# A decoder step on one core: the last twelve convolution taps split by columns, and the first eight heads reordered

**Profile.** One profiled execution on the slowest core, in us unless ns is written; L12 is line 12 of the kernel. 1 busy time (PEld: TensorE's weight loads), 2 busy tenths in 40 slices (PEclk: granted clock), 3 DMA queues, 4 the chain that ended last, 5 costly groups with the idle time before them and its releaser, 6 DMA issues.

```text
span 1534.8 us, 30527 instructions
## 1 busy us (share of the span) xinstructions
PE 1451.2 (95%) x10161; PEld 1337.3 (87%) x10161; DVE 1192.2 (78%) x2244; ACT 668.4 (44%) x1261; POOL 802.2 (52%) x920
## 2 busy tenths in 40 slices
PE   4999998899996888999999999999998999999999
PEld 4998776646874778899998999999998999999999
DVE  6799989999997786643587777678889776777775
ACT  4200147856445565642244434443444434444432
POOL 3633211050257852136266675776668766766673
PEclk9999999989996899999999999999999999999999
DMA  7303100120135433143023223333223333332222
GB/s 221 90 28 100 47 28 15 28 77 21 57 114 160 124 100 101 56 154 101 1 69 111 82 89 96 103 101 98 90 83 98 98 117 111 99 105 89 82 82 72
DMA packets 96769, 134.23 MB, mean 87 GB/s; under 512 B 15169, under 2 KB 51265, under 8 KB 96543
## 3 DMA queue, kind: packets, MB, share of 16 engines
q1 hardware_dynamic: 95154, 132.35, 27.3%
q10 hardware_dynamic: 1525, 0.73, 0.2%
HBM read 120.78 MB, written 12.63 MB: 87 GB/s over the span
## 4 chain that ended last, share of the span: by engine, by line
PE 60%; POOL 16%; issue 14%; DVE 6%; ACT 4%; DMA 0%; POOLq 0%; DVEq 0%; ACTq 0%
PE ps L1182 16%; PE ps L1183 16%; PE ps L1184 16%; POOL w_lo L1143 14%; PE ps L1510 3%; PE ps L1498 2%; PE ps L1433 1%; ACT rl L1932 1%; PE ps L1444 1%; PE ps L1482 1%; PE ps L1483 1%; DVE y L2483 1%; PE ps L1588 1%; DVE acc L2545 1%; PE ps L1632 1%
## 5 line engine op out<-in xcount | busy, mean ns | idle before, releaser
L1182 PE MATMUL ps<-hi_t,w_hi 128*128 128x272 f32 (+4 forms) x1672 | 497.2, 297 | 3.0 <-POOL w_lo L1143 2.5
L1183 PE MATMUL ps<-lo_t,w_hi 128*128 128x272 f32 (+4 forms) x1672 | 495.3, 296 | 0.0
L1184 PE MATMUL ps<-hi_t,w_lo 128*128 128x272 f32 (+4 forms) x1672 | 495.3, 296 | 0.0
L1182 PEld LDWEIGHTS ps<-hi_t,w_hi 128*128 128x128 f32 (+1 forms) x1672 | 314.6, 188 | 5.1 <-POOL w_lo L1143 3.0
L1183 PEld LDWEIGHTS ps<-lo_t,w_hi 128*128 128x128 f32 (+1 forms) x1672 | 314.4, 188 | 0.7
L1184 PEld LDWEIGHTS ps<-hi_t,w_lo 128*128 128x128 f32 (+1 forms) x1672 | 314.3, 188 | 0.6
L1143 POOL TENSOR_TENSOR w_lo<-w_raw,w_hi 128x256 fp32r<-128x256 f32 x264 | 201.4, 785 | 151.4 <-ACT w_hi L2214 150.1
L1143 POOL TENSOR_TENSOR w_lo<-raw_up,w_hi 128x256 fp32r<-128x256 f32 x264 | 217.2, 845 | 112.2 <-ACT w_hi L2214 112.0
L1182 PE MATMUL ps<-f_hi,w_hi 128*128 128x272 f32 x704 | 206.2, 293 | 7.9 <-DVE x L3093 7.1
L1183 PE MATMUL ps<-f_lo,w_hi 128*128 128x272 f32 x704 | 203.4, 289 | 0.0
L1184 PE MATMUL ps<-f_hi,w_lo 128*128 128x272 f32 x704 | 202.8, 288 | 0.0
(11 more groups left out here) (367 smaller groups left out, 2818.2 us busy)
## 6 DMA issues: line engine op xcount, KB each, us to landing
raw_up<-in_w_up SPq DMA_DIRECT2D x88, 256.0 KB, 2.9
w_raw<-in_w_gate SPq DMA_DIRECT2D x88, 256.0 KB, 2.7
w_f<-in_w_down SPq DMA_DIRECT2D x88, 256.0 KB, 2.8
w_raw<-in_w_in SPq DMA_DIRECT2D x16, 512.0 KB, 3.6
kt_b<-in_cache_kt SPq DMA_DIRECT2D x48, 128.0 KB, 2.4
v_b<-in_cache_v SPq DMA_DIRECT2D x48, 128.0 KB, 2.4
x<-in_x_t SPq DMA_DIRECT2D x8, 544.0 KB, 7.9
w_raw<-in_w_u SPq DMA_DIRECT2D x8, 512.0 KB, 3.8
```

The lines of the kernel that those rows point to most:

```text
L1182: pe.matmul(out, a_hi, b_hi, start=first, stop=False)
L1183: pe.matmul(out, a_hi, b_lo, start=False, stop=False)
L1184: return pe.matmul(out, a_lo, b_hi, start=False, stop=last)
```

**Timings so far.**

- median of 3 runs: 1533.8 us (1526.94 to 1534.15)
- the profiled execution, its own time: 1536.58 us
- its span in the trace: 1534.8 us
- mean granted TensorE clock: 0.979 of full speed
- busy: TensorE / VectorE / ScalarE / GpSimd: 1451.2 / 1192.2 / 668.4 / 802.2 us
- a load of 128 KB of cached keys, issue to landing, median: 2.4 us

**Task.**

```python
h = rms_norm(x, norm_g)
u_val, u_gate, q, k, v, qi, ki, wi = split(h @ w_in)
u = u_val * sigmoid(u_gate)                        # 512 channels
q, k = rope(rms_norm(q)), rope(rms_norm(k))        # 8 query heads, 4 key heads, 64 wide
y = depthwise_conv(concat([past_u, u]), dw_w) + dw_b          # width 31
y = silu(layer_norm(y, ln_g, ln_b))                # over the channels
score = sum_h wi * relu(qi . ki)                   # indexer, 16 heads
keep = top_k(score, 256)
attn = softmax(q . k[keep] / 8) @ v[keep]          # samples: paged cache of 1024 keys + 8 new
x = x + concat([y, attn]) @ w_out
x = x + (silu(rms_norm(x) @ w_gate) * (rms_norm(x) @ w_up)) @ w_down
```

**Change tried.** The last 12 taps (`HALVED`) in the order run over the first 384 columns only, as before in the fill up to head 44; their other 640 columns run in `later_columns`, at the heads of `REST_HEADS`, 45 to 53. What waited for all taps and needs these columns (the loads of `late_k`, the column sums of the second block) now waits for the 12 later instructions too; the first block's sums wait as before. `TILE_TAPS` deals the 38 taps out anew: 4, 5, 5, 6, 8, 10 over the tiles 0 to 5, those of tile 0 all at head 7 instead of heads 2 to 6. In the first eight heads the rotation of the last prompt query tile goes ahead of that of the sample queries (steps 3 to 1), ScalarE takes the sample queries one step sooner, VectorE lays them into `q_blk` at head 4 instead of 6, and GpSimd clears `q_blk` instead of VectorE.

```diff
-TILE_TAPS = (4, 7, 6, 7, 8, 6)
+TILE_TAPS = (4, 5, 5, 6, 8, 10)
+HALVED = 12
+REST_HEADS = (45, 46, 47, 49, 50, 51, 52, 53)
+def rotated(o):
+    return {LATE_QUERY: NT, LATE_QUERY + 1: NT - 1}.get(o, o + 1)
+FIRST_HALVED = CT * W - HALVED
...
                     if pr == NS // 2 - 1:
-                        sp.wait_ge(tap_done, CT * W)
+                        sp.wait_ge(tap_done, CT * W + HALVED)
...
             pool.wait_ge(q_zero, 4)
+            pool.memset(q_blk[:, :, :, :], 0.0).then_inc(q_zero, 1)
             query_inverses(LATE_QUERY + 1)
...
                 elif k == 1:
+                    pool.wait_ge(tap_done, CT * W + HALVED)
                     pool.wait_ge(var_mm, 1)
...
+                if n == 3:
+                    take_queries(SAMPLE)
                 if n in SAMPLE_AT:
...
-                if n == 4:
-                    take_queries(SAMPLE)
...
+                    if q >= FIRST_HALVED:
+                        up, yp = up[:, 0:BLOCKS[0][1]], yp[:, 0:BLOCKS[0][1]]
...
+            def later_columns(q):
+                ct, j = TAP_ORDER[q]
+                a = BLOCKS[0][1]
+                before = TAP_AT[ct, j - 1]
+                if before >= FIRST_HALVED:
+                    dve.wait_ge(tap_done, CT * W + before - FIRST_HALVED + 1)
+                else:
+                    dve.wait_ge(tap_done, before + 1)
+                dve.scalar_tensor_tensor(y[:, ct, a:S], u_a[ct - LATE][:, j + a:j + S],
+                                         kf[:, K_CW + ct * W + j:K_CW + ct * W + j + 1], y[:, ct, a:S],
+                                         ALU.mult, ALU.add).then_inc(tap_done, 1)
...
-            open_heads = [n for n in range(2, CONV_HEADS) if n % NH != LOWS_AT[n // NH] or n // NH == 5]
+            open_heads = [n for n in range(NH - 1, CONV_HEADS) if n == NH - 1 or n % NH != LOWS_AT[n // NH] or n // NH == 5]
...
             def sample_queries():
-                link(dve.memset(q_blk[:, :, :, :], 0.0))
+                dve.wait_ge(q_zero, 5)
                 dve.wait_ge(qt_ready, QUERY_ORDER.index(SAMPLE) + 1)
...
+                if n in REST_HEADS:
+                    place = REST_HEADS.index(n)
+                    for q in range(HALVED * place // len(REST_HEADS), HALVED * (place + 1) // len(REST_HEADS)):
+                        later_columns(FIRST_HALVED + q)
...
                 if n == 0:
                     query_squares(LATE_QUERY)
                 if n == 1:
+                    query_squares(LATE_QUERY + 1)
+                    query_rotation(LATE_QUERY + 1)
                     new_query_norm()
...
-                if n == 3:
-                    query_squares(LATE_QUERY + 1)
-                    query_rotation(LATE_QUERY + 1)
-                if n == 6:
+                if n == 4:
                     sample_queries()
```

More of the change, by code:

```diff
@@ L1258, in query_transposes @@
                 if i in IN_PLACE:
-                    pe.wait_ge(q_ready, NORMS.index(i) + 1)
+                    pe.wait_ge(q_ready, rotated(NORMS.index(i)))
                     source = query_tile(NORMS.index(i))[0]
@@ L2026, in store_query @@
             def store_query(o):
-                act.wait_ge(q_ready, o + 1)
+                act.wait_ge(q_ready, rotated(o))
                 act.dma_start(q_scr[NORMS[o], 0:rows_of(NORMS[o]), :], query_tile(o)[0]).then_inc(q_out[o % 3], 16)
@@ L2721, in query_rotation @@
                 t = NORMS[o]
-                if o > 0:
-                    dve.wait_ge(q_ready, o)
+                if rotated(o) > 1:
+                    dve.wait_ge(q_ready, rotated(o) - 1)
                 rope_tile(query_tile(o)[0].rearrange("p (h d) -> p h d", d=HD), t, NH).then_inc(q_ready, 1)
```

**Estimate beforehand.** In attention, the engine handing the next head its scores last was taken as the bound, VectorE in part, with TensorE nearly full beside it. Terms 3 + 5 - 1 - 6 gave 1 us gained: 1533 us, range 1525 to 1541.

**Effect.** New time over old: 1.0054, so slower.

The changed kernel takes 1539.75 us (median of 7 runs, 1536.68 to 1542.26), the kernel before 1531.1 us in the same comparison (7 runs, 1526.81 to 1534.15). The ratio is 1.0054, 95% interval 1.0036 to 1.0071: slower by about half a per cent, 8.65 us by the medians.

What follows compares the result with a forecast made beforehand.

Steps and rivals of the forecast that it cites:

- the keys would come late: Heads 53 on: last tap about 625 us, last key load landing at 636, scores due at 630.11; TensorE stands about 6 us.
- What the stall costs: Last sample pair's scores: TensorE standing for late cached keys was put at a loss of about 6 us.
- The reason given for the wait: Last pair's cached keys lie where the taps' source was, so their loads are issued once the last tap is done.
- 3 us in the first heads: First heads: query block copied two heads sooner, four taps at head 7 filling VectorE's 3.57 us idle time; 3 us gained.
- 5 us from the shorter taps: Heads 8 to 44: twelve taps cut to 384 columns save VectorE about 9 us; half counted, 5 us gained.
- 1 us given back: Heads 45 to 53: twelve 640-column pieces, estimated 0.8 us each, fall partly into VectorE's idle time; 1 us lost.
- the prediction's strongest way to be wrong: Taps hidden behind TensorE anyway: only 2 us back against 7 lost, 1539 us; slower by over 0.5% given 0.19.

**Why the time went up where a small gain was forecast.**

**The main cause.** The kernel runs heads 0 to 63 one after another, and the loads of the last sample pair's cached keys wait, in the changed kernel, for the last of the twelve later column pieces at head 53, instead of for the taps at head 44. That last piece ended at 620.53 us; sixteen loads of 128 KB took 9.53 us to issue, and such a load landed a median of 2.3 us after its issue; TensorE, ready for these keys at 625.42 us, stood 7.04 us, to 632.46. The kernel before had no idle time there. Then it ran slow: the scores' matmuls took a median of 1061 ns instead of 605, and from their start to the next head's mask it took 9.89 us instead of 7.25. With that one wait set back to the taps of head 44 and all else left as changed, the kernel took 1529.37 us instead of 1539.75, and was level with the kernel before (ratio 0.9992, interval 0.9980 to 1.0004). So this wait costs 10.4 us, more than the whole loss of 8.65 us.

**That the keys would come late: right.** The prediction had the chain from last piece to loads to scores, with the last piece near 625 us, the last landing at 636 and the scores due at 630, and so 6 us of idle time. The trace has the last piece at 620.5, the scores due at 625.4 and begun at 632.46, and 7.04 us of idle time: everything some 4 to 5 us earlier, as the heads before ran faster, and the gap about as forecast.

**What the stall costs: mis-sized, and this is one of the two terms that failed.** The prediction put 6 us, the idle time alone, and nothing for the clock behind it. The loss between heads 55 and 56 was 9.8 us: 7.0 us of idle time and 2.6 us in which TensorE worked slower behind it, with 0.1 us left over; by the medians the stall cost 10.4 us. TensorE's granted clock was 1.00 up to the idle time, fell during it, and was 0.50 in 632.46 to 637.00 us, right behind it: the lower of the clock's two levels, 1.2 instead of 2.4 GHz. The scores' matmuls took 1.75 times as long there. With the wait undone there is no idle time ahead of the scores, and the clock of 617 to 640 us is 1.00. The Trainium skill, "TensorE: Matmul & The Clock Gate", Part 1, says that "the default state is throttled, and activity releases the throttle". This trace agrees: the clock fell while TensorE stood for 7.04 us.

**The reason given for the wait: true only in part.** The prediction said that the keys lie where the taps' source was, and the description of the change says that their loads need the later columns. The first holds for channel tile 2. The twelve split taps all belong to channel tile 3, whose source and result lie outside the keys' memory, so the wait for them protects nothing, and the loads do not need the later columns.

**3 us in the first heads: right there, but the new deal-out of the taps was put at nothing, and this is the other term that failed.** The prediction counted 3 us for the new order of the first eight heads and never priced that the change also deals the taps out anew. The first sample maximum comes 19.78 us after the first head's mask, instead of 22.43 and 22.62 in two traces of the kernel before: 2.7 to 2.8 us sooner. The 3.57 us that VectorE idled ahead of it are filled with the four taps, as said. But the new deal-out puts ten taps instead of six into query tile 5, heads 40 to 47. With the new order and deal-out and no tap split, the lead of 3.1 to 3.9 us at head 40 was gone at head 45, VectorE being busy 20.83 of the 21.13 us between them, and the kernel took 1533.17 us against 1531.18 before (ratio 1.0017, interval 1.0003 to 1.0031): 2.0 us lost instead of 3 gained. That the deal-out took the gain is read from these traces; no run changed it alone.

**5 us from the shorter taps, 1 us given back: about the right size, against the new deal-out.** By the medians the split with its later pieces gained 3.8 us (1533.17 us without it, 1529.37 with it and the keys' loads waiting only for the taps of head 44), where the prediction had 4. But it gained them where it lightens the ten taps of query tile 5, and so mostly makes up for the deal-out: the whole change without the stall is level with the kernel before by its interval (1529.37 against 1531.18 us, ratio 0.9992). The estimates for the shorter instructions were low: 384 columns took 0.60 us at the shortest, not 0.55, and 640 columns 0.88 us, not 0.8. With 1.28 us for 1024 columns, these lie nearly on a line that has some 0.2 us at no columns, an estimate of the part that does not shrink.

**The sum.** In us by the medians, a loss with a minus:

| | forecast | measured |
|---|---|---|
| new order of the first heads, with the new deal-out | 3 | -2.0 |
| tap split, with the later pieces | 5 - 1 = 4 | 3.8 |
| stall for the last pair's keys | -6 | -10.4 |
| together | 1 | -8.6 |

The first line missed by 5.0 us and the third by 4.4, so the two share the miss about equally. The time came out close to the prediction's strongest way to be wrong (only 2 us come back, 7 are lost, 1539 us), but this is luck. That sum started from 1533.8 us, and the kernel before took 1531.1 in the comparison; its loss of 5 us was 8.65. Some 2 us did come back (1.8 by the medians), but not because the taps were hidden behind TensorE: the split brought 3.8 us, after the new order and deal-out had together lost 2.0.

**What stays open.** The place of the last heads in the traces puts the kernel without the stall 3.2 to 5.0 us ahead of before, the medians 1.8. The traced executions are no medians: that of the kernel without the stall took 1527.01 us, the lowest of its ten runs, those of the kernel before 1536.58 and 1533.67. Behind head 63 the six traces take 866.6 to 869.6 us, with the changed kernel (867.8) between the two of before (869.6 and 867.2), so no loss behind the attention shows. The runs of the kernel before spread over 9 us (1526.53 to 1535.49), and six traces differ by 4.3 us even where the programs are alike, ahead of the first head; why, was not traced.

**What to carry to other kernels.**

When work is moved later, look at every wait that counts it, and ask of each whether what it protects is really touched: a counter raised from "all" to "all and twelve more" cost 10.4 us here, for memory that the twelve never used. Price a stall of TensorE by the idle time and by the slower matmuls behind it, read from a stretch of a trace at the lower clock: here 7.0 us of idle time and 2.6 us behind it. And gains of two parts of a change add up only if neither pays for the other: here the tap split gained 3.8 us, and the new order and deal-out without it had lost 2.0.

**What the runs showed of the hardware.**

Splitting a VectorE instruction over 1024 float32 columns (1.28 us) into 384 and 640 columns (0.60 and 0.88 us) costs 0.20 us for each, which over twelve taps is 2.4 us. The sixteen loads of 128 KB went out from one queue in 8.76 to 9.99 us in six traces, whether they began at 581.18 us (9.53 us) or at 620.69 (9.53 us too); with a median of 2.2 to 2.4 us to land, they need some 11 to 12 us from the first issue to the last landing, an estimate from these numbers. TensorE's granted clock fell from 1.00 to 0.50 during an idle time of 7.04 us, and it still was 0.50 in the 4.54 us of work behind it.
